# A decoder step on one core: where the two input norms are multiplied in

**Trace summary.** How to read it: one execution, slowest core, us unless ns; L and a number is a source line. 1 busy time by engine, 2 the same in 40 slices (tenths; PEclk the granted TensorE clock), 3 DMA queues, 4 the chain that set the end, 5 groups by cost and what they waited for, 6 DMA issues and landing times. The chain is left out here.

```text
span 2191.5 us, 31077 instructions
## 1 busy us (share of the span) xinstructions
PE 2008.3 (92%) x11890; PEld 1632.7 (75%) x11890; DVE 1098.7 (50%) x1992; ACT 440.7 (20%) x966; POOL 359.0 (16%) x392
## 2 busy tenths in 40 slices
PE   5998998888998999999959999998889989999998
PEld 4775576744477999989957655666544879999898
DVE  3375985478015333355425669844770053333553
ACT  2123134324101000030021232342330010000400
POOL 2363250034100000000025434301240000000000
PEclk8899999678998999999969999985899999999999
DMA  3221230207411232232123203102272122232222
GB/s 118 72 90 42 64 98 1 79 1 236 157 39 39 82 112 78 77 80 80 54 65 121 77 12 115 39 1 80 63 245 85 39 78 77 78 115 66 80 80 68
DMA packets 183535, 174.31 MB, mean 80 GB/s; under 512 B 30946, under 2 KB 159234, under 8 KB 182866
## 3 DMA queue, kind: packets, MB, share of 16 engines
q1 hardware_dynamic: 178002, 157.55, 22.9%
q0 software_dynamic: 5376, 14.69, 2.2%
HBM read 158.03 MB, written 14.17 MB: 79 GB/s over the span
## 5 line engine op out<-in xcount | busy, mean ns | idle before, releaser
L1089 PE MATMUL psum<-x_high,w_split_even 128*128 128x272 f32 x1408 | 246.3, 293 | 18.9 <-DVE x_low L1891 18.9
L1089 PE MATMUL psum<-x_high,w_split_odd 128*128 128x272 f32 x1408 | 237.6, 288 | 0.0
L1089 PEld LDWEIGHTS psum<-x_high,w_split_even 128*128 128x128 f32 x1408 | 204.7, 192 | 23.0 <-issue 23.0
L1070 PE MATMUL psum<-h_high,w_split_even 128*128 128x272 f32 x1232 | 204.5, 287 | 1.7 <-issue 1.7
L1916 DVE TENSOR_TENSOR proj<-rawr,psum 128x544 f32<-128x544 f32 x44 | 31.7, 721 | 335.3 <-PE psum L1089 335.3
L1089 PEld LDWEIGHTS psum<-x_high,w_split_odd 128*128 128x128 f32 x1408 | 199.5, 188 | 0.0
L1070 PEld LDWEIGHTS psum<-h_high,w_split_even 128*128 128x128 f32 x1232 | 173.3, 188 | 2.5 <-issue 2.5
L1023 PE MATMUL psum<-h_high,x_high 128*128 128x512 f32 (+1 forms) x400 | 167.3, 418 | 1.5 <-ACT proj L804 1.5
L1023 PE MATMUL psum<-h_high,x_low 128*128 128x512 f32 (+1 forms) x400 | 161.5, 404 | 0.0
L1023 PE MATMUL psum<-ring_low,x_high 128*128 128x512 f32 (+1 forms) x400 | 160.7, 402 | 0.0
L619 POOL TENSOR_TENSOR ring_low<-ring,h_high 128x512 fp32r<-128x512 f32 (+1 forms) x96 | 158.2, 1648 | 7.7
(11 more groups left out here) (365 smaller groups left out, 3535.0 us busy)
## 6 DMA issues: line engine op xcount, KB each, us to landing
ring<-in_w_gate_up_dram SPq DMA_DIRECT2D x44, 1024.0 KB, 7.2
ring<-in_w_in_dram SPq DMA_DIRECT2D x14, 2048.0 KB, 8.2
ring<-in_w_down_dram SPq DMA_DIRECT2D x16, 1408.0 KB, 6.9
ring<-in_w_out_dram SPq DMA_DIRECT2D x4, 2048.0 KB, 8.8
cq<-in_cache_k_dram SPq DMA_DIRECT2D x48, 128.0 KB, 2.1
ring<-in_cache_k_dram SPq DMA_DIRECT2D x48, 128.0 KB, 2.9
x_spill<-x SPq DMA_DIRECT2D x2, 2176.0 KB, 13.7
x<-x_spill SPq DMA_DIRECT2D x2, 2176.0 KB, 11.5
```

The source lines that it names most:

```text
L1070: mm = pe.matmul(out[:, 512 * hf:512 * hf + HALF], down_part(c, w)[:, cols], v[:, HALF * hf:HALF * hf + HALF], start=(k == 0 and q == 0), ...
L1089: mm = pe.matmul(out[:, 512 * hf:512 * hf + HALF], w_part(f, w)[:, k, u, :], v[:, k, HALF * hf:HALF * hf + HALF], start=(k == 0 and q == 0 ...
```

**Timings so far.**

- time, median of 3 runs: 2205.91 us (2202.07 to 2206.02)
- profiled execution: its time, its span: 2193.07 us, 2191.5 us
- granted TensorE clock, mean: 0.928
- TensorE products busy: 2008.3 us (92%)
- VectorE busy: 1098.7 us (50%)
- ScalarE busy: 440.7 us (20%)
- GpSimd busy: 359.0 us (16%)

**Task.**

```python
def rmsnorm(x, g):
    xf = x.astype(jnp.float32)
    y = xf * lax.rsqrt(jnp.mean(xf * xf, axis=-1, keepdims=True) + NORM_EPS)
    return (y * g.astype(jnp.float32)).astype(x.dtype)

def project(x, g_mix_l, w_in_l):
    p = rmsnorm(x, g_mix_l) @ w_in_l
    ...

def finish_layer(x, m_out, a_out, w_out_l, g_ffn_l, w_gu_l, w_down_l):
    mix = jnp.concatenate([m_out.astype(x.dtype), a_out.astype(x.dtype)], axis=-1)
    x = x + mix @ w_out_l
    g, u = jnp.split(rmsnorm(x, g_ffn_l) @ w_gu_l, 2, axis=-1)
    return x + (jax.nn.silu(g) * u) @ w_down_l
```

**Modification.** Both norms: x is multiplied by the feature column alone ahead of the split; 1/rms of each token is multiplied in where the products are read from PSUM. For the token slabs it is the scale operand of ScalarE's evacuation, from a column that TensorE turns; for the convolution tiles VectorE reads the product in ScalarE's place and multiplies by a row of 1/rms; in the FFN VectorE multiplies the gate tile before silu and the silu after it. The squares have buffers of their own, their sums are taken between the first products, and VectorE's split of the FFN weights is issued in two halves.

```diff
-        sqv = cq[:, :].rearrange("p (k t) -> p k t", k=KT)
+        xgv = cq[:, :].rearrange("p (k t) -> p k t", k=KT)
+        sq1v = qk2[:, :].rearrange("p (k t) -> p k t", k=KT)
+        sq2v = proj[:, 8720:8720 + KT * T].rearrange("p (k t) -> p k t", k=KT)
+        rstd_in, rstd_conv = R4[:, 0:T], x[:, 1024:1024 + T]
...
-                def norm(squares, summed, rstd_ready, out):
-
-                    for k in range(KT):
-                        if squares is s_sq2:
-                            act.wait_ge(s_out_free, OUT0 + k + 1)
-                        act.activation(sqv[:, k, :], xv[:, k, :], ACT.Square).then_inc(squares, 1)
+                def rstd_of(sums, summed, rstd_ready, out):
+
                     act.wait_ge(summed, 1)
-                    step(act.activation(out, ps(4, 2).rearrange("p (h t) -> p h t", h=2)[:, :, 0:HALF], ACT.Ln,
+                    step(act.activation(out, ps(sums, 2).rearrange("p (h t) -> p h t", h=2)[:, :, 0:HALF], ACT.Ln,
                                         bias=eps[:, :], scale=1.0 / D))
                     act.activation(out, out, ACT.Exp, scale=-0.5).then_inc(rstd_ready, 1)
...
-                def token_tile(s, t, parts, func=ACT.Copy):
+                def token_tile(s, t, parts, func=ACT.Identity):
...
-                        ins = act.activation(dst[0:r, t], src, func)
+                        ins = act.activation(dst[0:r, t], src, func, scale=rstd_col[0:r, t:t + 1])
...
-                def read_conv(m):
-
-                    src = slot(CONV0 + m).rearrange("p (h t) -> p h t", h=2)
+                def place_history(m):
+
                     if m == 0:
                         act.wait_ge(s_qk_ready, 1)
                     if m >= 3:
                         act.wait_ge(s_conv_z, m - 2)
                         act.wait_ge(s_conv_done, m - 2)
-                    r_ = raw[m]
-                    hist = r_[:, 3 + SEQ:571].rearrange("p (b c) -> p b c", b=DB)
-                    act.activation(r_[:, 3:3 + HALF], src[:, 0, 0:HALF], ACT.Copy)
-                    act.activation(r_[:, 3 + HALF:3 + SEQ], src[:, 1, 0:SEQ - HALF], ACT.Copy)
-                    act.activation(hist[:, :, 0:3], convst[:, 24 * m:24 * m + 24].rearrange("p (b j) -> p b j", b=DB), ACT.Copy)
-                    act.activation(hist[:, :, 3:7], src[:, 1, SEQ - HALF:HALF].rearrange("p (b c) -> p b c", b=DB), ACT.Copy).then_inc(s_out_free, 1)
+                    hist = raw[m][:, 3 + SEQ:571].rearrange("p (b c) -> p b c", b=DB)
+                    act.activation(hist[:, :, 0:3], convst[:, 24 * m:24 * m + 24].rearrange("p (b j) -> p b j", b=DB), ACT.Copy).then_inc(s_hist, 1)
...
-                rstd = R4[:, 0:T].rearrange("p (h t) -> p h t", h=2)
-                norm(s_sq1, s_sum1, s_rstd1, rstd)
-
-
                 for k in range(KT):
                     act.wait_ge(s_xn_scaled, k + 1)
-                    act.activation(xh[:, k, :], sqv[:, k, :], ACT.Copy).then_inc(s_xn_high, 1)
-                src = slot(0)[:, 0:400].rearrange("p (t c) -> p t c", t=5)
-                act.activation(g80[:, 0:4, :], src[:, 0:4, :], ACT.Copy)
-                act.activation(g80[0:NS, 4, :], src[0:NS, 4, :], ACT.Copy).then_inc(s_out_free, 1)
+                    act.activation(xh[:, k, :], xgv[:, k, :], ACT.Copy).then_inc(s_xn_high, 1)
+                    act.activation(sq1v[:, k, :], xv[:, k, :], ACT.Square).then_inc(s_sq1, 1)
+                rstd_of(5, s_sum1, s_rstd1, rstd_in.rearrange("p (h t) -> p h t", h=2))
+                act.wait_ge(s_out_done, 1)
+                act.wait_ge(s_rstd_cols, 1)
+                for t, (_, r) in enumerate(TILES):
+                    ins = act.activation(g80[0:r, t, :], ps(7)[0:r, 80 * t:80 * t + 80], ACT.Identity, scale=rstd_col[0:r, t:t + 1])
+                ins.then_inc(s_out_free, 1)
...
-                norm(s_sq2, s_sum2, s_rstd2, rstd_ffn.rearrange("p (h t) -> p h t", h=2))
+                for k in range(KT - 1):
+                    act.wait_ge(s_out_free, OUT0 + k + 1)
+                    act.activation(sq2v[:, k, :], xv[:, k, :], ACT.Square).then_inc(s_sq2, 1)
+                act.wait_ge(s_out_done, OUT0 + KT)
+                for k in range(KT):
+                    if k == 4:
+                        act.wait_ge(s_out_free, OUT0 + KT)
+                        act.activation(sq2v[:, KT - 1, :], xv[:, KT - 1, :], ACT.Square).then_inc(s_sq2, 1)
+                    act.wait_ge(s_xn_scaled, KT + k + 1)
+                    act.activation(xh[:, k, :], xgv[:, k, :], ACT.Copy).then_inc(s_xn_high, 1)
+                rstd_of(4, s_sum2, s_rstd2, rstd_ffn.rearrange("p (h t) -> p h t", h=2))
                 for f in range(FT):
-                    act.wait_ge(s_out_done, FFN0 + 2 * f + 1)
-                    if f >= 2:
-                        act.wait_ge(s_up_free, f - 1)
-                    act.activation(sig(f), ps(0, 2).rearrange("p (h t) -> p h t", h=2)[:, :, 0:HALF], ACT.Silu).then_inc(s_gate_silu, 1)
+                    act.wait_ge(s_gate_scaled, f + 1)
+                    act.activation(sig(f), sig(f), ACT.Silu).then_inc(s_gate_silu, 1)
...
 
                 def sum_squares(squares, k):
 
+                    bank, src = (5, sq1v) if squares is s_sq1 else (4, sq2v)
                     pe.wait_ge(squares, k + 1)
                     for hf in range(2):
-                        mm = pe.matmul(ps(4 + hf)[:, 0:HALF], ones, sqv[:, k, HALF * hf:HALF * hf + HALF],
+                        mm = pe.matmul(ps(bank + hf)[:, 0:HALF], ones, src[:, k, HALF * hf:HALF * hf + HALF],
                                        start=(k == 0), stop=(k == KT - 1))
                     return mm
 
-                for k in range(KT):
-                    mm = sum_squares(s_sq1, k)
-                mm.then_inc(s_sum1, 1)
-
                 pe.wait_ge(s_vec_in, 16 * 5)
-                pe.transpose(ps(6)[:, 0:80], vec[0:80, :], ident[0:80, 0:80])
+                pe.transpose(ps(0)[:, 0:80], vec[0:80, :], ident[0:80, 0:80])
                 for m in range(8):
-                    mm = pe.transpose(ps(7)[:, 24 * m:24 * m + 24], R4[0:24, 3072 + P * m:3072 + P * m + P], ident[0:24, 0:24])
+                    mm = pe.transpose(ps(1)[:, 24 * m:24 * m + 24], R4[0:24, 3072 + P * m:3072 + P * m + P], ident[0:24, 0:24])
                 mm.then_inc(s_conv_state_turned, 1)
 
 
                 pe.wait_ge(s_w_low, 1)
-                out = slot(0)
                 for t, (c, r) in enumerate(TILES):
                     for k in range(KT):
                         if t == 0:
                             pe.wait_ge(s_xn_ready, k + 1)
                         for q, (v, w) in enumerate(((xh, small_high), (xl, small_high), (xh, slab_low(0)))):
-                            mm = pe.matmul(out[0:r, 80 * t:80 * t + 80], v[:, k, c:c + r], w[:, k, :],
+                            mm = pe.matmul(ps(7)[0:r, 80 * t:80 * t + 80], v[:, k, c:c + r], w[:, k, :],
                                            start=(k == 0 and q == 0), stop=(k == KT - 1 and q == 2))
+                        if t == 0:
+                            sm = sum_squares(s_sq1, k)
+                    if t == 0:
+                        sm.then_inc(s_sum1, 1)
                 mm.then_inc(s_out_done, 1)
+                pe.wait_ge(s_vec_copied, 1)
                 token_chunk(0, 0)
+                pe.wait_ge(s_rstd1, 1)
+                for t, (c, r) in enumerate(TILES):
+                    mm = pe.transpose(ps(5)[0:r, t:t + 1], rstd_in[0:1, c:c + r], ident[0:1, 0:1])
+                mm.then_inc(s_rstd_cols_turned, 1)
...
-                sum_squares(s_sq2, KT - 2)
-                sum_squares(s_sq2, KT - 1).then_inc(s_sum2, 1)
 
                 for f in range(FT):
                     split_tile(f, 0)
+                    if f == 0:
+                        sum_squares(s_sq2, KT - 2)
+                        sum_squares(s_sq2, KT - 1).then_inc(s_sum2, 1)
                     split_tile(f, 1)
...
-                dve.tensor_copy(convst[:, :], ps(7)[:, 0:192])
-                dve.tensor_copy(vT[:, :], ps(6)[:, 0:80]).then_inc(s_vec_copied, 1)
+                dve.tensor_copy(vT[:, :], ps(0)[:, 0:80])
+                dve.tensor_copy(convst[:, :], ps(1)[:, 0:192]).then_inc(s_vec_copied, 1)
                 dve.wait_ge(s_vec_copied, 1)
 
-                rstd = R4[:, 0:T]
-                dve.wait_ge(s_rstd1, 1)
                 for k in range(KT + 1):
                     if k < KT:
-                        dve.scalar_tensor_tensor(out=sqv[:, k, :], in0=xv[:, k, :], scalar=vT[:, 32 + k:33 + k],
-                                                 in1=rstd, op0=ALU.mult, op1=ALU.mult).then_inc(s_xn_scaled, 1)
+                        dve.tensor_scalar(xgv[:, k, :], xv[:, k, :], vT[:, 32 + k:33 + k], None, ALU.mult).then_inc(s_xn_scaled, 1)
                     if k >= 1:
                         dve.wait_ge(s_xn_high, k)
```

(67 more changed lines are left out.)

**Outcome.** The kernel now needs 1.5% less time.

The changed kernel takes 2171.51 us (median of 4 runs, 2164.5 to 2178.52) against 2204.05 us before: ratio 0.9852, 95% interval 0.9818 to 0.9887, so 32.5 us less by the medians. The profiled executions have spans of 2169.0 us and 2191.5 us, 22.5 us apart. A single kernel's executions differ by up to 30 us, with the granted clock of TensorE, so medians decide here and the traces say where time goes.

What follows compares the result with a forecast made beforehand. TensorE was taken to bound the kernel, idle behind VectorE at both norms. Gains of 2 x (9 + 12) = 42 us, less 4 us for convolution evacuations, gave 2168 us, 38 us less, range 2152 to 2184.

Steps and rivals of the forecast that it cites:

- the two norms: Input and FFN norm of both layers: TensorE waits less for VectorE; 2 x (9 + 12) = 42 us gained.
- FFN norm: First gate tile's k steps: columns scaled in advance, last k step 13.5 us earlier; net 12 us a layer.
- the estimate of the last k step: FFN norm, second layer: last k step starts near 1763 instead of 1776.78, 13.5 us earlier.
- the late 1/rms of the first gate tile: FFN norm: first gate tile waits for 1/rms and pushes the next weight split back, some 1.5 us lost.
- The two more multiplies per pair: Rest of the FFN: two added VectorE multiplies per pair of tiles, claimed hidden under TensorE.
- Input norm: Head of each layer: x_low no longer waits for 1/rms, eight steps end near 1125; 9 us earlier.
- The convolution tiles: VectorE takes ScalarE's evacuation of 16 tiles, about 1 us each; a quarter of 16 us may show: 4 us.
- rival way to a slower time: FFN pairs and convolution evacuations together: 60 us lost against 42 gained, 2224 us; chance of slower 0.04.
- VectorE's multiplies ahead of each silu: Rival's first half, in the FFN: TensorE waits for the next split weights, 1 us at each of 44 pairs.
- the convolution evacuations fully exposed at 16 us: Rival's other half: all 16 us of VectorE's evacuations of the convolution tiles show in the time.

**Why the prediction came out close, and which step of it missed.**

The prediction said 2168 us, 38 us less than before; 2171.5 us was measured, 32.5 us less, inside the range of 2152 to 2184. That it came this close is in part luck: the two norms gave more than was forecast, about 53 us for 42 (the changed kernel with ScalarE left to read the convolution tiles took 2146.4 us for 2199.4 before), and moving that reading to VectorE took back 21 to 25 us where 4 were forecast.

- **FFN norm, said to gain 12 us a layer.** The stretch from the output projection to the last up tile is 14.7 and 13.7 us shorter. Put in alone, this part makes the kernel 1.1% faster (2169.6 us for 2199.4, ratio 0.9888, interval 0.9837 to 0.9940), nearly the measured whole (ratio 0.9852, run again 0.9873). This is the main cause of the measured gain: the first FFN products no longer wait for squares, their sums and 1/rms; TensorE's waits for x_low there fell from 18.9 to 2.3 us. The mechanism and the estimate of the last k step hold: it starts 7.9 us after the last add instead of 21.3, 13.4 us earlier for a forecast of 13.5. Part of the gain is clock: the same products keep TensorE busy 6.4 and 5.4 us less, at 1.00 instead of 0.98 and 0.99. What was taken off for the late 1/rms of the first gate tile, 1.5 us a layer, didn't come: the trace has no wait of TensorE for a split weight. The two more multiplies per pair cost nothing either: VectorE is busy 162 us in a stretch of 356.
- **Input norm, said to gain 9 us a layer.** It gains 11.8 and 11.0 us in its own stretch. In the second layer the first product and the last x_low both come 7.8 us earlier (9 forecast), and the stretch, 27.0 us for 30.2, gives the other 3.2 us. For part of it the granted clock is 1.00, where the half clock (0.50, 1.2 GHz) held all through before. The Trainium skill, page "TensorE: Matmul & The Clock Gate", section "Part 1: The HAM clock gate", has these two levels and puts the lower one down to an idle TensorE. The trace agrees on the levels, and only in part on the cause: before, the engine waited 6.4 us ahead of the stretch and between its k steps, at half clock; after, it was busy 26.97 of 27.00 us, yet the clock fell to half in the middle of that, having been full (1.00) from 20 to 30 us, where TensorE was busy 2.91 us of ten:

```profile
33.00:40.00 7.00, 7.00 (x25) 5.79 (x25) 7.00 (x9) 5.51 (x10) 4.56 (x5) 1.00 0.47 139
40.00:59.40 19.40, 19.40 (x129) 18.66 (x127) 3.91 (x4) 5.14 (x6) 4.88 (x4) 0.73 0.08 18
```

- **The convolution tiles, said to show a quarter of VectorE's 16 us, 4 us in all.** This term is mis-sized and is the step that failed. With ScalarE evacuating these tiles again (their 1/rms left out), and everything else of the change in place, the kernel took 2146.4 us, 0.9758 of before where the changed kernel is 0.9852: the move to VectorE costs about 21 us by the ratios, 25 us by the medians. With the input norm's part alone it costs the same again: 2170.6 us (0.9892) with ScalarE, 2200.1 us (1.0006) with VectorE. So the whole gain of the input norm is paid out again in the stages behind it, and what is left of the 32.5 us is the FFN norm's, 25 to 30 us when put in alone. It is the engine and not the values: with VectorE multiplying by ones instead of 1/rms the changed kernel took 2168.3 us.

The waits alone do not make up these 21 to 25 us. In the convolution stage TensorE's waits do grow by 9.4 us over both layers, in each from 11.0 to 15.7 us, those for the tails of the last tile from 1.3 to 4.0. But part of that comes back at once, in a shorter wait right behind. The end of the stage shows both. Before, ScalarE reads the last tile at once (first layer):

```profile
399.95 0.41 PE L1039 MATMUL psum<-x_high,ring_low 128*128 128x272 f32 x2
400.40 0.40 ACT L772 ACTIVATE rawr<-psum 128x272 f32<-128x272 f32 x1 [2.00 <-PE psum L1039]
...
401.68 1.03 PE L1292 MATMUL psum<-con,tails 128*27 128x128 f32 x8 [1.31 <-POOL tails L634]
...
408.00 1.09 PE L1315 MATMUL psum<-con,ring 128*128 128x128 f32 x4 [5.29 <-ACT xn L909]
```

After, VectorE first finishes a pick of the sample's keys that stands ahead in its program:

```profile
400.60 0.41 PE L1044 MATMUL psum<-x_high,ring_low 128*128 128x272 f32 x2
...
401.14 1.24 DVE L1699 MAX8 small<-pen_s 32x8 f32<-32x1056 f32 x1
...
402.49 1.23 DVE L1700 MATCH_REPLACE8 pen_s<-small,pen_s 32x1056 f32<-32x1056 f32 x1
403.75 0.44 DVE L1711 TENSOR_TENSOR rawr<-psum,x 128x272 f32<-128x272 f32 x1
...
405.02 1.88 PE L1302 MATMUL psum<-con,tails 128*27 128x128 f32 x8 [4.01 <-POOL tails L641]
```

The wait behind the tails, 5.29 us before, is then only this long, and ends at 410.02:

```profile
PE psum L1325 <- ACT xn L908: 3.1, 1, 3.1
```

The prediction counted the evacuation's own length, about 1 us a tile, and not the queue it joins. That queue makes the tails wait 2.7 us longer, the wait behind them is 2.2 us shorter, and from the last two convolution products to the first product behind that wait it is 9.42 us (410.02 - 400.60) instead of 8.05 (408.00 - 399.95), so 1.4 us more a layer.

What the prediction had no term for is the clock. In the stages from the index scores to the output projection, with the input norm's part in place, VectorE's evacuation made both layers 18.5 us longer than ScalarE's with the FFN norm's part in place and 24.9 us longer without it. TensorE's busy time for the same products makes 16.0 and 24.7 us of these, its idle time 2.5 and 0.2 us, and the mean clock is 0.86 to 0.87 for 0.88 to 0.89. So nearly all of the loss in these stages is the same products at a lower granted clock, as far as the modelled busy time tells; whether the moved waits bring the clock down is not settled. The kernel before with VectorE's evacuation has the longer waits as well, yet by its median it is only 5.4 us slower (0.23%; interval 0.16% faster to 0.63% slower). By single traces, the middle stages of both layers together are 12.8 us longer with VectorE's evacuation alone, 10.4 us with the changed kernel's early start but ScalarE's evacuation, and 28.9 us with both (31.0 us when the changed kernel ran again), so the two cost more together than one by one; but single traces also carry the clock's own scatter. Whether it is the length or the place of a wait that moves the half-clock stretches was not tried.

Of the rival way to a slower time, one half, VectorE's multiplies ahead of each silu holding up the split weights by 1 us at each of 44 pairs, didn't occur at all. The other half, the convolution evacuations fully exposed at 16 us, falls short of the 21 to 25 us measured and has another mechanism: TensorE's idle time hardly grew.

**What to carry to other kernels.**

Where the first product waits for a factor that can just as well be multiplied in behind the product, put it there: here that was worth 14 us a layer at one norm, with the later multiplies hidden. For an evacuation that changes engine, look at what stands ahead of it in the new engine's program and who waits for it, but follow the chain past the first wait: a wait longer by 2.7 us delayed the work behind it by 1.4 us. Compare TensorE's busy time for the same products as well as its waits: here the busy time, at a lower granted clock, took the whole gain of the second place. A change of two parts is timed part by part: the FFN part alone is as fast as both.

**What the runs showed of the hardware.**

- Full and half clock move about without any change in TensorE's work. The same 160 and 192 products behind the convolution stage took 38.0 + 56.6 us with the clock nearly at half through the first piece (0.52), and 27.4 + 70.8 us when it rose for about 10 us and fell again. These two sum to 94.6 and 98.2 us. It is not fixed by the kernel: the changed kernel, run again, took 27.4 + 64.0 us in its first layer.
- A busy TensorE does not by itself have the full clock. In the kernel before, between 411 and 431 us, TensorE was busy 20.00 of 20.00 us (as modelled) at 0.50.
- One kernel's executions spread by 30 us (before: 2183.4 to 2213.1 us in 19 runs, mean clock 0.916 to 0.930), while the four runs of the changed kernel with ScalarE's evacuation stayed within 6.5 us at 0.938 to 0.939.
- A multiply of 128x544 by one column takes VectorE 0.50 us, the one with a second tensor took 0.78. The Trainium skill, page "VectorE: DVE Perf Modes", section "Mode 2×_2P — use both read ports for one tensor", gives that faster mode to operations with a single tensor source; the trace agrees in direction. With GpSimd splitting weights beside it, a subtraction of 0.71 us took 1.79.
